# A hybrid decoder step: order of the projection's ring loads (second conv weight group and third value tile exchanged) and place of the fourth key gather

## The edit

In `PAIRS`, c1 goes to index 12 and V 2 to index 13 (they were at 13 and 12). So c1 now takes the place of K 3 (index 6) and V 2 the place of c0 (index 7); V 4 (index 18) takes the place of c1, and V 5 (index 19) that of V 2. On GpSimd, the gather of K 3 moves from behind the mask building to the place ahead of the wait for the first keys, and that wait now covers four gathers and not three.

```diff
         PAIRS = [("w", "q"), ("w", "k"), ("K", 0), ("K", 1), ("w", "v"), ("K", 2), ("K", 3), ("w", "c0"), ("V", 0), ("V", 1), ("K", 4), ("K", 5),
-                 ("V", 2), ("w", "c1"), ("V", 3), ("K", 6), ("w", "c2"), ("K", 7), ("V", 4), ("V", 5), ("w", "z"), ("V", 6), ("V", 7),
+                 ("w", "c1"), ("V", 2), ("V", 3), ("K", 6), ("w", "c2"), ("K", 7), ("V", 4), ("V", 5), ("w", "z"), ("V", 6), ("V", 7),
                  ("o", 0), ("o", 1)]
...
                     keep(v, [[2 * b, nb], [0, b]], ALU.is_ge, 2 * b - 1, -1)
-                for s in range(3):
+                gather_keys(3)
+                for s in range(4):
                     pair_wait(pool, "K", s)
                 c(pool.tensor_copy(MASKS[hi, :], MASKS[lo, :]))
...
                 c(pool.memset(nS65[:, HD:HD + 1], -BIG))
-                gather_keys(3)
                 def silu(j):
```

## The program it belongs to

```python
def mixer_layer(h, conv_buf, s0, past_k, past_v, w_in, ...):
    proj = h @ w_in                                   # 1024 x (1536 conv + 512 gate + 16 + 1536 q,k,v)
    qkv_g, z_g, beta_in, a_in, qkv_s = jnp.split(proj, [c1, c2, c3, c4], axis=-1)
    conv_out, conv_new = causal_short_conv(qkv_g, conv_buf, conv_w)   # width 4, SiLU
    o_g, s_new = gated_delta_chunked(...)             # delta rule on the conv outputs
    k_all = jnp.concatenate([past_k, ks], axis=1)     # past: 1024 keys of each of 8 sequences, in pages
    v_all = jnp.concatenate([past_v, vs], axis=1)
    o_s = stick_breaking(qs, k_all, v_all, ...)       # attention without softmax
    return jnp.concatenate([o_g, o_s], axis=-1) @ w_out, ...
# then x + mixer, and a mixture of 32 experts (top 4) of width 1024
```

## Baseline

| what | value |
|---|---|
| median of 3 runs | 1251.15 us (1248.06 to 1251.51) |
| span of the profiled execution | 1246.8 us |
| PE busy in the span | 96% |
| DMA share of the chain that ended last | 19%, at the experts' weights |
| projection's matmuls (L513) | x448, idle before them 5.6 us, of which 4.8 us for a DMA of w_in into the ring |

### One profiled run, no edit

One profiled execution on the slowest core, in us unless ns is written; L12 is line 12 of the kernel. 1 busy time (PEld: TensorE's weight loads), 2 busy tenths in 40 slices (PEclk: granted clock), 3 DMA queues, 4 the chain that ended last, 5 costly groups with the idle time before them and its releaser, 6 DMA issues.

```text
span 1246.8 us, 18342 instructions
## 1 busy us (share of the span) xinstructions
PE 1196.7 (96%) x7340; PEld 516.0 (41%) x7340; DVE 444.9 (36%) x937; ACT 228.7 (18%) x389; POOL 94.9 (8%) x173
## 2 busy tenths in 40 slices
PE   8998998999999999999999999999999999999996
PEld 6765665875333333333333333323332333333332
DVE  3575826537431331322231322313132222231324
ACT  3312257235020101101020101101010101020202
POOL 6213312611000000000000000000000000000000
PEclk9998999999999999999999999999999999999999
DMA  9788971419999999999999999999999999999994
GB/s 323 283 337 295 331 253 37 152 33 392 369 400 421 414 428 428 426 427 427 426 427 428 428 426 429 428 429 426 428 428 429 427 427 428 429 426 428 428 425 168
DMA packets 66590, 464.34 MB, mean 372 GB/s; under 512 B 18510, under 2 KB 18510, under 8 KB 38758
## 3 DMA queue, kind: packets, MB, share of 16 engines
q1 hardware_dynamic: 65336, 446.59, 87.1%
q0 software_dynamic: 1152, 16.78, 3.4%
q10 hardware_dynamic: 46, 0.18, 0.1%
HBM read 459.82 MB, written 3.70 MB: 372 GB/s over the span
## 4 chain that ended last, share of the span: by engine, by line
PE 63%; DMA 19%; ACT 1%; DVE 1%; issue 1%; SPq 0%; DVEq 0%; ACTq 0%
PE bank L2291 22%; DMA ring<-in_w_up 19%; PE bank L2306 9%; PE bank L2326 8%; PE bank L2248 4%; PE bank L2227 4%; PE bank L1570 2%; PE bank L2231 1%; PE bank L2252 1%; PE bank L1361 1%; PE bank L1422 1%; PE bank L2353 1%; PE bank L1432 1%; PE bank L1435 1%; PE bank L2334 1%
## 5 line engine op out<-in xcount | busy, mean ns | idle before, releaser
L2291 PE MATMUL bank<-ring,work 128*64 128x512 f32 x1056 | 244.5, 605 | 17.3 <-DMA ring<-in_w_up 17.3
L2326 PE MATMUL bank<-ring,work 128*64 128x512 f32 x736 | 162.8, 594 | 3.0 <-ACT work L2423 3.0
L2291 PEld LDWEIGHTS bank<-ring,work 128*64 128x64 f32 x1056 | 76.7, 139 | 178.9 <-issue 151.0
L513 PE MATMUL bank<-hoT,ring 128*128 128x288 f32 x448 | 116.2, 416 | 5.6 <-DMA ring<-in_w_in 4.8
L2479 DVE TENSOR_TENSOR Xw<-Xw,bank 128x512 f32<-128x512 f32 x64 | 43.8, 688 | 213.6 <-PE bank L2248 213.6
L2291 PE MATMUL bank<-work 128*64 128x512 f32 x256 | 113.1, 595 | 0.0
L2413 ACT ACTIVATE work<-bank 128x1024 f32<-128x1024 f32 x16 | 16.4, 1025 | 491.4 <-PE bank L2231 463.7
L2306 PE MATMUL bank<-ring,work 128*64 128x512 f32 x448 | 106.3, 595 | 0.0
L2291 PE MATMUL bank<-hoT,work 128*64 128x512 f32 x224 | 99.1, 595 | 0.0
L513 PEld LDWEIGHTS bank<-hoT,ring 128*128 128x128 f32 x448 | 85.2, 194 | 31.5 <-issue 7.8
L2326 PEld LDWEIGHTS bank<-ring,work 128*64 128x64 f32 x736 | 51.6, 137 | 102.0 <-issue 101.0
(11 more groups left out here) (429 smaller groups left out, 1307.9 us busy)
## 6 DMA issues: line engine op xcount, KB each, us to landing
ring<-in_w_up SPq DMA_DIRECT2D x94, 2048.0 KB, 24.9
ring<-in_w_down SPq DMA_DIRECT2D x28, 2048.0 KB, 26.9
work<-in_w_up SPq DMA_DIRECT2D x19, 2048.0 KB, 20.8
ring<-in_w_down SPq DMA_DIRECT2D x36, 1024.0 KB, 26.5
hoT<-in_w_up SPq DMA_DIRECT2D x15, 2048.0 KB, 25.1
work<-in_w_down SPq DMA_DIRECT2D x9, 2048.0 KB, 25.1
ring<-in_cache_v SPq DMA_DIRECT2D x64, 256.0 KB, 5.0
hoT<-in_w_down SPq DMA_DIRECT2D x8, 2048.0 KB, 29.9
```

Of the source, the lines that this page charges most:

```text
L513: ins = pe.matmul(bank[:, i % 2, 0:T], w[:, k, :], hT[:, k, :], start=k == 0, stop=k == KD - 1)
L2291: ins = pe.matmul(bank[CAP * e:CAP * e + CAP, g, :], xT[:, k, CAP * e:CAP * e + CAP], weight(c0 + ch + e, k % 2 * RSLOT + 512 * g), start= ...
L2326: ins = pe.matmul(bank[CAP * e:CAP * e + CAP, 4 + m, :], aT[:, k, CAP * e:CAP * e + CAP], weight(c0 + ch + e, k % 4 * D + 512 * m), start= ...
```

## Forecast, written ahead of the run

TensorE was taken to bound the projection, running without a gap but for one hole; 7.66 us saved less 3 us of short waits gave 4.7 us off, so 1246.5 us, range 1242 to 1251 (faster 0.62, same 0.31, slower 0.07).

## Timing with the edit

The kernel now needs 0.74% more time.

The changed kernel takes 1258.82 us (median; 1257.92 to 1260.90) where the kernel before took 1249.67 us (1248.06 to 1251.51) beside it: ratio 1.0074, 95% interval 1.0061 to 1.0088. It is slower by about 9 us; the forecast was 4.7 us faster. The profiled execution has a span of 1257.2 us (1246.8 before).

A forecast was written before the change was run, and what follows sets the result against it.

The forecast's parts named there:

- the old hole: TensorE's projection, first c1 tile: 4.83 us weight wait plus 2.83 us slower matmuls; 7.66 us, all on the path, should go.
- the term for V 3: Projection, values of sequence 3: V 3 goes out about 4 us later, a wait of 1 to 2 us possible.
- all short waits: Projection: 3 us of the 7.66 us gain counted as given back in short waits.
- key gathers: GpSimd's earlier key gather: nothing counted, since TensorE shows no wait for keys or masks.
- z and the last values: Projection's end: z and last value tiles come only 1 to 4 us earlier, while TensorE wants them 7.66 earlier.
- The rival that was named: Projection: values 2 to 4 late, two holes, 15 us for 7.66 saved, ending at about 1258; slower given 0.07.
- The earlier fourth gather: GpSimd's key gather moved ahead: nothing counted for it, as TensorE shows no wait for keys or masks.

## Review

### Why the prediction was wrong

**The main cause.** The change was to take away a hole in TensorE's work, a wait of 4.83 us for the c1 weights with slow matmuls behind it, and it did. But it made V 3, the values of sequence 3, loaded by SyncE, run beside GpSimd's gathers of the keys of sequences 6 and 7. While these ran, the DMA engines took about as many packets of one queue as of the other, though the gathers' packets are eight times as large: 229 packets with 3.49 MB of gather against 225 packets with 0.43 MB of SyncE's loads in 10 us. V 3's last page landed 16.2 us after issue, and TensorE stood for 13.25 us and then ran 40 matmuls 1.6 us slower.

With the two gathers cut to an eighth of their bytes, in packets of 4 KB and not 16 KB, and every issue left in its place, the kernel took 1249.84 us against 1249.97 us for the kernel before: the traffic of these two gathers carries the whole loss of 0.74%. Bytes alone aren't the measure. The same 0.52 MB sent into only 16 partitions, in 16 KB packets, still made TensorE wait 6.85 us, and that kernel took 1255.94 us.

By the Trainium skill's page "DMA: Bandwidth & Descriptors", section "Queues, rings and completion order", each DMA engine goes round the queues that have work, a whole packet at a time; the trace agrees, with 229 to 225 packets here, and 92 to 92 where the gathers ran beside the c2 weights.

**Right: the old hole goes, about 7.6 us.** The forecast said that the c1 weights, sent out some 20 us earlier, would be there in time, and that the slow clock behind the wait would go too. The load went out at 78.57 us in place of 97.31; the first c1 tile followed without a wait and took 4.15 us in place of 6.88. The granted clock there was 1.00, before 0.56.

**Wrong: the term for V 3, 1 to 2 us.** The forecast held this wait within 3 us for all short waits together. It put V 3's issue about 4 us later than before. That is right: it came 8.7 us later by the trace's clock, of which 4.1 are a late start of the profiled execution that the change doesn't cause. It then let V 3 land as before, and didn't ask what else would be on the DMA engines at that time. Without the gathers beside it the number nearly holds: with the gathers held back until V 3 had landed, TensorE waited 0.88 us there. With both gathers beside V 3 it waited 13.25 us, with one of them 7.65 us. The term was mis-sized by 11 to 12 us, more than the whole gain of the hole. The 3 us for all short waits measured 15.8: 13.25 for V 3, 1.6 for slow matmuls behind it, and 0.93 for the last values.

**Why the two met.** In GpSimd's order the gathers stand behind the SiLU of the fourth conv tile, which waits for ScalarE's sigmoid; ScalarE makes it after copying out the first c1 tile, the very tile that the old hole held up. Taking the hole away let the gathers go 3.5 us earlier by the trace's clock (113.41 for 116.96), about 7.6 earlier against the tiles ahead. V 3 came later at the same time. Before, 10 us lay between V 3's last issue and the first gather; after, the gather came 2 us ahead of it. The forecast counted nothing for key gathers because TensorE showed no wait for keys. TensorE didn't wait for keys after the change either; it was the keys' traffic that it paid for.

**Wrong in size, and in no way decisive: z and the last values come late.** The forecast expected z, the last weight group, and the last values to come too late by up to 3 us. The wait at the last values was 0.93 us, and there was none for z.

**The rival that was named.** As the strongest way to slower the forecast gave two holes like the old one, 15 us in all, because values come late, and a time of about 1258 us. The measured 1258.82 us lies there, and the new hole with its slow matmuls cost 14.9 us. But it was one hole and not two, and its cause, the gathers beside V 3, wasn't in that rival: late issue alone was worth 0.88 us. That the number fits is in part luck.

**The earlier fourth gather: nothing, as said.** Moved alone, the kernel took 1250.27 us against 1250.89 us.

**What stays open.** With the gathers' bytes cut, the one profiled execution ended the projection 4.8 us earlier than the profile before, the net gain that the forecast had, yet the median of the runs shows no gain (ratio 0.9997, interval 0.9981 to 1.0013; the forecast's 4.7 us would be 0.996), and the runs spread from 1245.68 to 1253.89 us. What spreads them, and where the gain goes, wasn't settled. So the gathers' traffic explains why the kernel became slower; that it would have been 4.7 us faster without it isn't shown. Why 0.52 MB into 16 partitions holds up V 3 so long is open too. No order was found that keeps the gathers clear of all loads: held back behind V 3, they hit the c2 weights instead (a wait of 10.08 us, 1257.05 us against 1250.89); sent out earlier, they hit V 2 (a wait of 6.80 us for V 3 behind it, 1255.45 us against 1250.89).

### What to carry to other kernels

When a change moves a transfer, list what else is on the DMA engines from its new issue to its landing, on other queues too, and what the change itself sets free to start. Here two queues shared the engines by packets and not by bytes, so a load in 2 KB packets beside a gather in 16 KB packets got about a tenth of the engines' time (11.7%), and everything behind it on its queue waited too. A hole on the busiest engine may be what keeps two transfers apart, as the wait for c1 did here; before it is closed, look for what it was holding back.

### What the runs showed of the hardware that was not expected

- Sharing by packets: from 118 to 128 us the gathers' queue moved 229 packets and 3.49 MB, SyncE's queue 225 packets and 0.43 MB, 43 GB/s against 402 GB/s once the gathers were through.
- The gathers into few partitions were slow for their bytes. 0.52 MB into 16 partitions, in 16 KB packets, took 20.9% of the 16 engines' time over 12 us; the same bytes over 128 partitions, in 4 KB packets, took 11.5% over 13 us: 40 against 24 engine-microseconds (time summed over the engines).
- The start of TensorE's work isn't the same in each execution. The first 64 matmuls of the projection took 15.79 us in the profile before, 18.78 in that of the changed kernel, and 18.47 with the fourth gather moved alone, which moved no time. All this lies ahead of anything that the change touches: in the changed kernel the moved gather goes out at 35.55 us, when these matmuls are done. From 18 to 20 us one of them took 406 ns on average in the profile before and 684 ns in that of the changed kernel; from 24 us on 406 ns in both. Two profiles of single executions can so differ by 3 us at the start, and only the medians say what a change is worth.
